# Mixer: index-key and stick-value columns as one slab and one product, with the products around the index heads in another order

### What does this kernel compute?

```python
def hybrid_mixer(h, w_in_l, qn, kn, lb, onorm, w_sb_l, w_dsa_l, w_hg_l, w_out_l):
    (sq, sk, sv, dq, dk, dv, iq, ik, iw, hq, hf, hi, hg,
     g_sb, g_dsa, g_hg) = jnp.split(h @ w_in_l, _split_points(), axis=-1)
    y_sb = stick_breaking_attention(heads(sq, N_SB), heads(sk, N_SB), heads(sv, N_SB)) @ w_sb_l
    q_i = partial_rope(heads(iq, N_IDX), pos)           # index queries, 8 heads of 64
    k_i = partial_rope(ik[:, :, None, :], pos)[:, :, 0]  # index key, 64 columns; iw has 8
    y_dsa = dsa_attention(q, k, dv, q_i, k_i, iw) @ w_dsa_l   # top 64 keys by the index score
    o = hgrn2(heads(hq, N_HG), heads(hf, N_HG), heads(hi, N_HG), lb)
    o = rms_norm(o, onorm) * jax.nn.silu(heads(hg, N_HG))
    mixed = sigmoid(g_sb) * y_sb + sigmoid(g_dsa) * y_dsa + sigmoid(g_hg) * (o @ w_hg_l)
    return mixed @ w_out_l
```

### What does the change do?

The slab of 72 columns (index key and index weights) and that of the 384 stick-value columns become one slab of 456 columns in two pieces, loaded by two transfers, and one product, which stands where the 72-column product stood. The stick values' own product is gone. The recurrence inputs (512 columns) come behind the index heads, and a stick query/key product now stands ahead of each head group; the groups are of three, three and two heads. VectorE splits one slab fewer ahead of the index heads and none behind the last group, and waits for the eviction of the recurrence inputs before it uses the recurrence's output gate. Since a slot may now take two transfers, the counts that ScalarE waits for are precomputed per slab.

```diff
+    def loads(self, slot):
+        return [(self.shaped(slot), self.source)]
+
+class JoinedSlab(Slab):
+    def __init__(self, name, w, row, chunks, groups):
+        self.parts = [Slab(name, w, row, chunks, col, n) for col, n in groups]
+        self.name, self.chunks, self.width = name, chunks, sum(n for _, n in groups)
+    def loads(self, slot):
+        out, at, view = [], 0, self.shaped(slot)
+        for part in self.parts:
+            out.append((view[:, :, at:at + part.width], part.source))
+            at += part.width
+        return out
...
-        for c, n in TOKEN_GROUPS[:3]:
+        for c, n in TOKEN_GROUPS:
             out += wide("2.tok", win, c, n)
+        out += [JoinedSlab("2.tok", win, k * 4 * P, 4, JOINED) for k in range(2)]
         for c in range(4):
             out += tall("2.hqf", win, C_HQ + c * 256)
-        out += wide("2.tok", win, *TOKEN_GROUPS[3])
         for c in range(3):
             out += tall("2.sqk", win, C_SQK + c * 256)
-        out += wide("2.tok", win, *TOKEN_GROUPS[4])
+        out += wide("2.hi", win, C_HI)
...
-TOKEN_GROUPS = ((C_DQ, 512), (C_IQ, 512), (C_IQ + 512, 72), (C_HI, 512), (C_SV, 384))
+TOKEN_GROUPS = ((C_DQ, 512), (C_IQ, 512))
+JOINED = ((C_IQ + 512, 72), (C_SV, 384))
...
-        act.wait_ge(m.landed[n % RING], 16 * (n // RING + 1))
+        act.wait_ge(m.landed[n % RING], m.landings[n])
...
# tensor_mixer
-    tensor_wide(pe, L, m, "2.tok", x, m.a)
-    pe.wait_ge(m.v.drained, L.emptied(m.v))
     for heads in INDEX_GROUPS:
+        tensor_tall(pe, L, m, "2.sqk", x, m.a)
+        if heads[0] == 0:
+            pe.wait_ge(m.v.drained, L.emptied(m.v))
         for h in heads:
             tensor_scores(pe, L, m, m.i_qT[rows(h), h // 2, :], m.i_kT[rows(h), :], m.a)
-        tensor_tall(pe, L, m, "2.sqk", x, m.a)
-    tensor_wide(pe, L, m, "2.tok", x, m.a)
+    tensor_wide(pe, L, m, "2.hi", x, m.a)
...
-INDEX_GROUPS = ((0, 1), (2, 3, 4), (5, 6, 7))
+INDEX_GROUPS = ((0, 1, 2), (3, 4, 5), (6, 7))
...
# scalar_mixer: the joined product's two evictions, in the place of the 72-column one
+    scalar_split(act, L, m, 2)
+    for t in range(TT):
+        act.wait_ge(m.a.full, L.next(m.a.full))
+        bank = L.filled(m.a)
+        act.activation(m.b_idx[:, t, 512:584], bank[:, 0:72], ACT.Copy)
+        act.activation(m.b_sv[:, t, :], bank[:, 72:456], ACT.Copy).then_inc(m.a.drained, L.up(m.a.drained))
...
# vector_recurrence
+    dve.wait_ge(m.a.drained, gated)
     dve.tensor_tensor(m.b_on, m.b_on, m.b_hig[:, :, 256:512], ALU.mult).then_inc(m.o_ready, L.up(m.o_ready))
...
# vector_pick_keys
+    for c, heads in enumerate(INDEX_GROUPS):
+        L.up(m.a.drained)
...
-        L.up(m.a.drained)
-        vector_lows(dve, L, m)
+        if c < 2:
+            vector_lows(dve, L, m)
+    L.up(m.a.drained, 2)
...
# vector_mixer, behind the turned blocks
-    for _ in range(2):
-        vector_lows(dve, L, m)
-    L.up(m.a.drained, 4 + 2)
+    vector_lows(dve, L, m)
+    L.up(m.a.drained, 4)
     vector_pick_keys(dve, L, m)
-    vector_recurrence(dve, L, m, layer, lb, rest)
+    vector_recurrence(dve, L, m, layer, lb, rest, L.at(m.a.drained))
```

More of the change, by code:

```diff
@@ L310, in weight_stream, with landings @@
     return out, before_experts
-TOKEN_GROUPS = ((C_DQ, 512), (C_IQ, 512), (C_IQ + 512, 72), (C_HI, 512), (C_SV, 384))
+TOKEN_GROUPS = ((C_DQ, 512), (C_IQ, 512))
+JOINED = ((C_IQ + 512, 72), (C_SV, 384))
+def landings(stream):
+    return [16 * sum(len(slab.parts) if isinstance(slab, JoinedSlab) else 1 for slab in stream[n % RING:n + 1:RING])
+            for n in range(len(stream))]
 def ple_slabs(w, i):
@@ L1691, in sync_experts @@
         sp.wait_ge(m.m_read, last * ITEM_SLABS + (ITEM_SLABS + index - MRING + 1))
-        sp.dma_start(slab.shaped(m.slots[slot]), slab.source).then_inc(m.landed[slot], 16)
+        for to, source in slab.loads(m.slots[slot]):
+            sp.dma_start(to, source).then_inc(m.landed[slot], 16)
     held = [place is m.arena_slots[2] for _, place in fixed.places].index(True)
@@ L2434, in scalar_mixer @@
     act.activation(m.small[:, 140:148], m.small[:, 140:148], ACT.Exp).then_inc(m.exps, L.up(m.exps))
-    for out in (m.b_dqkv[:, :, 0:512], m.b_idx[:, :, 0:512], m.b_idx[:, :, 512:584]):
+    for out in (m.b_dqkv[:, :, 0:512], m.b_idx[:, :, 0:512]):
         scalar_tokens(act, L, m, out)
+    scalar_split(act, L, m, 2)
[4 more added lines that the diff above has]
+        act.activation(m.b_sv[:, t, :], bank[:, 72:456], ACT.Copy).then_inc(m.a.drained, L.up(m.a.drained))
     for c in range(4):
@@ L2445, in scalar_mixer @@
             scalar_root(act, L, m, 14)
+    for c, heads in enumerate(INDEX_GROUPS):
+        scalar_queries(act, L, m, c)
+        for h in heads:
+            act.wait_ge(m.a.full, L.next(m.a.full))
+            bank = L.filled(m.a)
+            if h >= 3:
+                act.wait_ge(m.picked, L.next(m.picked))
+            act.activation(m.sp[h % 3], bank[:, 0:384], ACT.Relu).then_inc(m.a.drained, L.up(m.a.drained))
+    L.up(m.picked, 3)
     scalar_split(act, L, m, 2)
@@ L2451, in scalar_mixer @@
         act.activation(m.b_hig[:, t, 256:512], bank[:, 256:512], ACT.Silu).then_inc(m.a.drained, L.up(m.a.drained))
[L2452 to L2461, removed]
     scalar_split(act, L, m, 2)
@@ L2626, in vector_recurrence_fields, with vector_recurrence @@
     dve.wait_ge(m.vector_step, L.at(m.vector_step))
-def vector_recurrence(dve, L, m, layer, lb, rest):
+def vector_recurrence(dve, L, m, layer, lb, rest, gated):
     levels = len(HALVES)
@@ L2692, in vector_pick_keys @@
 def vector_pick_keys(dve, L, m):
-    for heads in INDEX_GROUPS:
+    for c, heads in enumerate(INDEX_GROUPS):
+        L.up(m.a.drained)
         for h in heads:
@@ L2814, in vector_mixer @@
         logits(h)
-    L.up(m.a.drained, 2 + 5 * 2 + 2 + HEADS_S + 2 * HEADS_S)
+    L.up(m.a.drained, 5 * 2 + 2 + HEADS_S + 2 * HEADS_S)
     dve.wait_ge(m.a.drained, L.at(m.a.drained) - 2 * HEADS_S)
@@ L2860, in build @@
         m.stream, m.before_experts = weight_stream(w)
+        m.landings = landings(m.stream)
         block = ctx.enter_context(nc.Block())
@@ L2998, in sync_stream @@
             sp.wait_ge(m.slabs_read, n - RING + 1)
-        sp.dma_start(m.stream[n].shaped(m.slots[n % RING]), m.stream[n].source).then_inc(m.landed[n % RING], 16)
+        for to, source in m.stream[n].loads(m.slots[n % RING]):
+            sp.dma_start(to, source).then_inc(m.landed[n % RING], 16)
 def sync_embedding(sp, m, i):
```

### What does the profiler show before the change?

One profiled execution on the slowest core, in us unless ns is written; L12 is line 12 of the kernel. 1 busy time (PEld: TensorE's weight loads), 2 busy tenths in 40 slices (PEclk: granted clock), 3 DMA queues, 4 the chain that ended last, 5 costly groups with the idle time before them and its releaser, 6 DMA issues.

```text
span 2655.4 us, 32717 instructions
## 1 busy us (share of the span) xinstructions
PE 2524.3 (95%) x13527; PEld 2137.8 (81%) x13527; DVE 1889.1 (71%) x1979; ACT 1460.8 (55%) x1361; POOL 0.2 (0%) x4
## 2 busy tenths in 40 slices
PE   7998999987999999999999999899889999998999
PEld 6977997866888888888888887787669988876898
DVE  5656456547889898888888897668665565866654
ACT  4343335544767676767667675545653345555432
POOL 0000000000000000000000000000000000000000
PEclk9999999998999999999999999899999999998999
DMA  7544854328999999999999994344135545522553
GB/s 242 190 136 141 228 190 158 127 97 288 368 342 363 342 365 336 367 338 358 343 351 354 351 354 151 120 147 158 64 127 175 190 143 171 163 78 97 171 190 127
DMA packets 301812, 597.59 MB, mean 225 GB/s; under 512 B 13552, under 2 KB 105952, under 8 KB 301664
## 3 DMA queue, kind: packets, MB, share of 16 engines
q1 hardware_dynamic: 301664, 595.50, 64.9%
HBM read 594.41 MB, written 1.05 MB: 224 GB/s over the span
## 4 chain that ended last, share of the span: by engine, by line
PE 84%; DVE 10%; ACT 4%; issue 1%; DMA 1%; SPq 0%; DVEq 0%; ACTq 0%
PE ps L213 82%; DVE ring_rounded L714 3%; ACT high_rounded L701 1%; DVE arena_rounded L2099 1%; PE ps L1817 1%; DMA ring<-in_w_down_dense 1%; DVE arena L2615 0%; DVE xT_rounded L650 0%; ACT arena L1354 0%; DVE h L899 0%; PE ps L1334 0%; DMA ring<-in_w_in_a 0%; DVE arena L2745 0%; DVE xT L644 0%; DVE arena L2598 0%
## 5 line engine op out<-in xcount | busy, mean ns | idle before, releaser
L213 PE MATMUL ps<-high_rounded,arena_rounded 128*128 128x512 f32 x2768 | 868.8, 395 | 14.8 <-DVE arena_rounded L724 8.1
L714 DVE TENSOR_TENSOR ring_rounded<-ring,high_rounded 128x2048 fp32r<-128x2048 f32 (+3 forms) x231 | 512.9, 2230 | 264.3 <-ACT high_rounded L701 263.2
L701 ACT ACTIVATE high_rounded<-ring 128x2048 fp32r<-128x2048 f32 (+3 forms) x231 | 430.4, 1864 | 365.1 <-PE ps L213 336.4
L213 PEld LDWEIGHTS ps<-high_rounded,arena_rounded 128*128 128x128 f32 x2768 | 517.6, 190 | 127.0 <-DVE arena_rounded L724 9.3
L213 PE MATMUL ps<-ring_rounded,arena_rounded 128*128 128x512 f32 x1000 | 394.2, 394 | 0.0
L213 PE MATMUL ps<-xT_high_rounded,high_rounded 128*128 128x256 f32 x1280 | 364.0, 284 | 14.3 <-DVE xT_rounded L650 7.5
L213 PE MATMUL ps<-xT_rounded,high_rounded 128*128 128x256 f32 x1280 | 361.7, 283 | 0.0
L213 PE MATMUL ps<-xT_high_rounded,ring_rounded 128*128 128x256 f32 x1280 | 361.7, 283 | 0.0
L213 PE MATMUL ps<-arena_rounded 128*128 128x512 f32 x928 | 357.0, 395 | 2.5 <-DVE arena_rounded L2118 2.3
L2099 DVE TENSOR_TENSOR arena_rounded<-arena,high_rounded 128x2048 fp32r<-128x2048 f32 x136 | 309.1, 2287 | 31.8 <-ACT high_rounded L1881 31.8
L1881 ACT ACTIVATE high_rounded<-arena 128x2048 fp32r<-128x2048 f32 x136 | 258.9, 1916 | 65.7 <-PE ps L213 65.6
(11 more groups left out here) (283 smaller groups left out, 2912.4 us busy)
## 6 DMA issues: line engine op xcount, KB each, us to landing
arena<-in_w_down_moe SPq DMA_DIRECT2D x88, 1024.0 KB, 5.2
arena<-in_w_up_moe SPq DMA_DIRECT2D x72, 1024.0 KB, 5.6
ring<-in_w_gate_moe SPq DMA_DIRECT2D x56, 1024.0 KB, 5.3
arena<-in_w_gate_moe SPq DMA_DIRECT2D x56, 1024.0 KB, 5.5
ring<-in_w_in SPq DMA_DIRECT2D x50, 1024.0 KB, 5.1
ring<-in_w_up_moe SPq DMA_DIRECT2D x40, 1024.0 KB, 5.3
ring<-in_w_up SPq DMA_DIRECT2D x32, 1024.0 KB, 5.4
ring<-in_w_down SPq DMA_DIRECT2D x32, 1024.0 KB, 4.9
```

The source lines that it names most:

```text
L213: return self.pe.matmul(out, lhsT, rhs, start=start, stop=stop, skip_group_check=True)
L701: act.activation(as_rounded(m, m.highs[n % HIGHS][:, 0:size]), m.slots[n % RING][:, 0:size], ACT.Copy).then_inc(m.rounded, 1)
L714: dve.tensor_tensor(as_rounded(m, slot), slot, as_rounded(m, m.highs[n % HIGHS][:, 0:size]), ALU.subtract).then_inc(m.slabs_split, 1)
```

### How fast was the old version?

| | |
|---|---|
| median of 3 runs | 2654.04 us (2649.95 to 2654.06) |
| profiled execution, its own time | 2657.15 us |
| its span | 2655.4 us |
| mean granted TensorE clock | 0.976 |
| TensorE matmul busy | 2524.3 us, 95% of the span |
| VectorE busy | 1889.1 us, 71% |
| ScalarE busy | 1460.8 us, 55% |
| chain that ended last | TensorE 84%, VectorE 10%, ScalarE 4% |

### What was predicted before the run?

The prediction took TensorE to bound the mixers of the last two layers: 5.3 us removed less 1.6 us added, net 3.7 us per layer, 7.4 us for two, giving 2646.5 us, range 2642 to 2652.

### Faster or slower?

The edit hardly moved the run time (-0.4%).

| | before | after |
|---|---|---|
| median of 9 runs | 2653.42 us (2649.95 to 2654.06) | 2641.05 us (2637.39 to 2648.06) |
| ratio | | 0.996, 95% interval 0.9951 to 0.9968 |
| profiled execution, its own time | 2657.15 us | 2637.39 us |
| its span | 2655.4 us | 2635.6 us |
| TensorE matmul instructions | 13527 | 13431 |

The kernel became faster, by 10.6 us as the ratio has it (8.5 to 13), by 12.4 us from median to median. The 96 matmuls fewer are the two times 48 of 72 columns. The profiled execution after is the fastest of its nine, and 6.3 us of its lead were there before the first mixer began (its norm's matmuls start at 1681.76 us, against 1688.09), where nothing was changed; so stages are compared by their lengths, not by their place.

What follows compares the result with a forecast made beforehand.

Steps and rivals of the forecast that it cites:

- The forecast sum, 7.4 us: In the last two layers' mixers: 5.3 us of narrow matmuls removed, 1.6 us of widening added, net 3.7 us per layer.
- VectorE keeps up with the shorter stretch: Ahead of the levels: TensorE arrives 3.7 us sooner, VectorE about 3; the 1.9 us of ScalarE's split cover the rest.
- The order doesn't give it back: Around the index heads: joined product 4.6 us longer ahead of the turns, yet the last head ends about 1 us earlier.
- The rival, a late key pick that eats the gain (2655 us): Key pick keeps its start or late gate slabs stall TensorE, about 4 us per layer; within 0.2% had chance 0.18.

### Why the prediction had the direction right and the size too small

**The main cause.** The 72-column matmuls were dear in two ways, and joining them to the 384 stick-value columns removed both. First their own starts: 48 starts per layer at 0.111 us make 5.3 us, while widening 48 matmuls from 384 to 456 columns costs 1.6 us, net 3.7 us per layer. Second, in both mixers of the profiled execution before, TensorE's granted clock fell from 1.00 to 0.50 4 to 5 us into these matmuls and stayed there for 6.9 us, into the midst of the next product. With the narrow product only padded to 256 columns, and everything else as before, the clock stayed at 1.00 and the kernel took 2648.82 us against 2654.34, ratio 0.9979 (0.997 to 0.9989); the piece of the chain around it fell from 25.3 to 22.4 us. That is 3.0 us per layer. 3.7 and 3.0 make 6.7 us, and the two mixers of the changed kernel are 6.5 and 6.9 us shorter in the profiled executions.

**The forecast sum, 7.4 us: right as far as it went, and a term was missing.** It priced the matmuls from start to start, 5.3 us of narrow ones removed and 1.6 us of widening added in each layer, and the traces after bear out its numbers: those of 456 columns start 0.206 us apart (1710.45 to 1720.14 for 48 of them), as estimated. The measured gain is 10.6 us by the ratio (8.5 to 13), 12.4 us by the medians. The step that failed was to take the spacing of the narrow matmuls from two of them early in the run, at full clock, and to give them no effect on what stands behind. The spacing was 0.111 us for about the first four fifths of the 48, then 0.213, and 0.213 for about half of the next product. So the forecast had the stage up to the end of the turned heads (the blocks that TensorE turns for the index heads) 4.6 us longer, as the stick values move there, and it became only 1.6 and 1.5 us longer. The clock term, 3.0 us in each of the two mixers that were profiled, covers what was missed, 3.2 us by the ratio and 5.0 by the medians. The forecast time, 2646.5 us, was too high; the median of 2641.05 us lies 1 us below the lower end of the stated range, while 0.996 of the earlier median (2643.4 us) lies within it.

**"VectorE keeps up with the shorter stretch": right, by a small margin.** The forecast had the levels of the recurrence begin earlier and run as before. From the turned heads to the levels' end the stage fell from 124.2 to 115.8 us in both mixers, 8.4 us, which is what the 48 stick-value matmuls took there (48 times 0.173 is 8.3). Counted from the turned heads, VectorE's floor of the gates, its last step ahead of ScalarE's logarithm, came 7.6 us sooner than before, and the split that TensorE releases 8.4 us sooner; the forecast had VectorE gain 0.7 us less than TensorE as well. In the first mixer VectorE had that floor ready at 1799.2, and ScalarE's logarithm, which needs it, began at 1802.1, still behind the split.

**"The order doesn't give it back": right, and it is what keeps the join's gain.** With the join alone undone (the stick values moved to the front and the new order kept, but as two products) the kernel took 2652.14 us, ratio 0.9996 (0.9985 to 1.0007): nothing that can be measured. With the join alone, the old order, it took 2647.96 us, ratio 0.998, which is 6.9 us behind the changed kernel. Moving the stick values to the front takes 8.3 us of products from behind the last index head, where they had covered VectorE's pick of the 64 best keys. In the old order ScalarE then waits 0.9 us for VectorE, TensorE stands for 2.0 us instead of 1.2, and behind that stand its granted clock fell to 0.50 in both mixers, so that the next 48 matmuls took 12.8 us instead of 11.3. The stage takes 118.6 us instead of 115.8: 0.9 us are ScalarE's wait, 1.6 the clock, and the last 0.4 lie ahead of both. The expectation was that 3 to 4 us would be given back in all; it had no term for the clock. Another 0.6 to 0.9 us per layer lie in the stage behind. That stage's length differs as much where its code is the same (105.4 and 108.7 us in the two mixers with the join undone), so no cause is given for them.

**The rival, a late key pick that eats the gain (2655 us):** didn't occur in the changed kernel. With the old order around the index heads, ScalarE did wait 0.9 us for VectorE and 6.9 us of the gain were gone, so the danger was real.

**What stays open.** Twice 6.7 us is more than the 10.6 us measured (8.5 to 13). The profiled executions show single cases: the clock fell in both mixers of the kernel before, but with 384 columns ahead of the narrow ones in only one of two. An average comes from the mean granted clock of each execution: 0.9776 over 25 executions of the kernel before, 0.9796 over ten with the narrow product padded. As time lost, (1 - clock) times the span, that is 59.5 and 54.0 us, a difference of 5.5 us, equal to what the padding gained (its interval: 3 to 8 us). For the changed kernel the same count gives 55.7 us over nine executions, 3.8 less than before; with the 7.4 us of the starts that makes 11.2 us, an estimate, between the 10.6 and 12.4 measured. What in the narrow matmuls brings the fall, and why it once stayed away, is not shown.

### What carries over to other kernels?

A product with few moving columns is dear out of proportion, first because each of its matmuls costs nearly as much as one of 256 columns (0.111 against 0.114 us from start to start here), and second because it may drag down the clock for itself and its neighbours. Join it to a wider product, or pad it, which was free here and gave half of the gain. When a product is moved off a stretch, look what it covered there: other products must take its place, or an engine behind comes late. And price a run of matmuls over its whole length, and check the sum against the piece of the chain that holds it: here 21.8 us by the starts at full clock stood against 25.3 us on the chain, visible before the change was made. The distance of two evictions can mislead, as the first may have waited for ScalarE: for the narrow product it was 1.38 us in the second mixer, 0.115 us per matmul, though the clock had fallen there too.

### What did the runs show of the hardware?

TensorE's granted clock fell to half, from 2.4 to 1.2 GHz, while the engine was never idle: in the stretch where it fell, matmuls and weight loads were both busy for 2.50 of 2.50 us. What went before it was 4 to 5 us of back-to-back matmuls with 72 moving columns; the spacing went from 0.111 to 0.213 us, for the tall product behind them as well. The Trainium skill, "TensorE: Matmul & The Clock Gate", section "What's actually happening", states these two levels, 1.2 and 2.4 GHz, set by how busy TensorE has been; this case's trace agrees on the levels, with 0.50 and 1.00 and nothing steady between them. On the cause it doesn't, as far as busy is what the profile calls busy: the clock fell without a moment of idle time. Of four runs of 48 narrow matmuls profiled (two in the kernel before, two with the join undone) three fell. On the input side of the mixers, tall products of 256 columns, 0.114 us apart, kept the clock at 1.00 in every kernel here when no narrow ones came before them.

The clock also fell behind an idle stretch: with the old order TensorE stood for 2.0 us in each mixer, and the matmuls of 512 columns behind it started 0.43 us apart instead of 0.23 for about 3 us. Behind the 1.2 us for which it stood in the changed kernel the clock stayed at 1.00.
